# A decoder layer's opening: x tiles loaded behind the key weight tile, norms in two parts and further ahead

### What does this kernel compute?

```python
def rmsnorm(x, g):
    y = x * lax.rsqrt(jnp.mean(x * x, axis=-1, keepdims=True) + EPS)
    return y * g

mod = silu(c) @ w_ada + b_ada                       # (B, 6D)
sh1, sc1, gt1, sh2, sc2, gt2 = split(mod, 6)
h = rmsnorm(x, g_norm_mix) * (1.0 + sc1) + sh1
x = x + gt1 * mixer(h, ...)      # h @ w_in gives conv inputs, q, k, v, o, gates i and f, merge gates
h = rmsnorm(x, g_norm_ffn) * (1.0 + sc2) + sh2
x = x + gt2 * conv_ffn(h, ...)
return rmsnorm(x, g_final)
# in the mixer: a chunkwise mLSTM; its matrix state C_t = f_t C_{t-1} + i_t k_t v_t^T
# runs over all earlier positions of the sequence
```

### What was edited?

Seven things are altered. SyncE waits for the fifth weight tile (the key tile) instead of the third before it asks for x tiles 4 and up. A norm is issued in two parts, ScalarE's and VectorE's, which `norm_upto` places separately. A schedule by key projection sets how far ahead each part stands, and ScalarE's part runs up to 13 tiles ahead of the projection. Four more places, `xfr`, hold front tiles 4 to 7. All but the last front tile are normed, in ScalarE's part, within the prefix's loop. The front loop issues what is left of them. Two of the four units of stage 0's key projection stand in the prefix's gate chain instead of in the stage's.

```diff
--- before.py
+++ after.py
@@ -275,6 +275,7 @@
         nsb = at("F", 16384, [128, 512])
         shn = [at("F", 18432 + i * 2048, [128, 512]) for i in range(2)]
         bkbc = at("E", 3 * 2048, [128, 512], BF16)
+        xfr = [at("E", 8192 + i * 2048, [128, D], BF16) for i in range(4)]
 
 
         r_wslot = RL("wslot", NSLOT)
@@ -654,24 +655,46 @@
             i = xbuf[n]
             assert XQ["held"][i] == n
             p = xseq[n][1]
-            norm_to(xt[i][0:p, :], [r_xt[i]], dst[0:p, :], r_dst, p)
+            yield from norm_parts(xt[i][0:p, :], [r_xt[i]], dst[0:p, :], r_dst, p)
             del XQ["held"][i]
             ask_x()
 
-        def xprefix(c):
-            norm_x(c, xnp[c], r_xnp[c])
+        front_tiles = []
+        r_xfr = RL("xfr", 4)
+
+        def x_tile(n):
+
+            if n < NPF:
+                return norm_x(n, xnp[n], r_xnp[n])
+            f = n - NPF
+            t_, r_ = (xnb[f], r_xnb[f]) if f < 4 else (xfr[f - 4], r_xfr[f - 4]) if f < 8 else (xnb[0], r_xnb[0])
+            front_tiles.append((t_, r_, xseq[n][1]))
+            return norm_x(n, t_, r_)
+
+        XN = {"a": 0, "b": 0, "gen": {}}
+
+        def norm_upto(na, nb):
+
+            while XN["a"] < na or XN["b"] < nb:
+                if XN["b"] < nb and XN["b"] < XN["a"]:
+                    next(XN["gen"].pop(XN["b"]), None)
+                    XN["b"] += 1
+                else:
+                    g_ = x_tile(XN["a"])
+                    next(g_)
+                    XN["gen"][XN["a"]] = g_
+                    XN["a"] += 1
 
         S.dma("pool", bvbc[:], brow_d[:, 512:1536].partition_broadcast(128), writes=[r_bv])
         ask_x(4)
         if plan is not None:
-            k_, v_ = r_wslot[W["slot_of"][2]].w
+            k_, v_ = r_wslot[W["slot_of"][4]].w
             S._wait("sp", {k_: v_})
         ada_cols(2)
         ada_cols(3)
         ada_cols(0)
         ask_x()
-        for c in range(4):
-            xprefix(c)
+        norm_upto(4, 4)
         ada_cols(1)
         gain(G1, r_G1, 8, PC_GMIX)
 
@@ -694,25 +717,14 @@
                  reads=[r_bank[b], r_bk], writes=[r_kwp[c]])
             gate_mm(src, r_src, c, o, p, GBK)
 
-        front_tiles = []
-
-        def front_norm(f):
-            j = state["xnb"]
-            state["xnb"] = (j + 1) % 4
-            norm_x(NPF + f, xnb[j], r_xnb[j])
-            front_tiles.append((xnb[j], r_xnb[j], xseq[NPF + f][1]))
-
         tgroup(0)
-        for g in range(4):
-            for i in range(4):
-                if g < 3:
-                    xprefix(g * 4 + 4 + i)
-                elif i < 3:
-                    front_norm(i)
-                if g < 3 and i == 3:
-                    tgroup(g + 1)
-                kproj(g * 4 + i)
-            if g == 1:
+        for c in range(NPF):
+            ahead = (0, 1, 1, 1, 1, 2, 2, 3, 3, 4, 4, 5, 5, 6, 7, 8)[c]
+            norm_upto(min(c + 5 + ahead, NPF + 8), min(c + 5 + ahead // 2, NPF + 8))
+            if c in (3, 7, 11):
+                tgroup(c // 4 + 1)
+            kproj(c)
+            if c == 7:
                 allow_w(6, r_xt[xbuf[13]])
         gate_evac(graw, r_graw, GBK, 0, NPF - 1, 128)
         gate_evac(graw, r_graw, GBK, NPF - 1, NPF, PLAST)
@@ -1281,16 +1293,18 @@
         for g in range(3):
             S.reuse(r_h0[g], r_xt[6:10])
         for g in range(3):
-            tiles, front_tiles = front_tiles[0:3], front_tiles[3:]
-            if g == 0:
-                front_norm(3)
+            if g < 2:
+                norm_upto(NPF + 8, NPF + 6 + g * 2)
+            else:
+                norm_upto(NPF + 9, NPF + 9)
+            tiles = front_tiles[g * 3:g * 3 + 3]
             transp(tiles, hT, LAY[0][0][g * 3][0], r_h0[g], G1, r_G1, SH1)
-            for f in range(g * 3 + 4, min(g * 3 + 7, 9)):
-                front_norm(f)
+            if g == 1:
+                norm_upto(NPF + 9, NPF + 9)
         allow_w(1 << 30, r_xt[xbuf[NPF + 8]])
         stage_gates(0, r_h0)
         r_pre = r_xnp + r_kwp + [r_bk]
-        hooks0 = {"B": r_kwp, "C": r_xt[2:6], "D": r_xnp, "E": r_xnp + [r_bk], "F": [r for i in range(2) for r in r_hTp[i]]}
+        hooks0 = {"B": r_kwp, "C": r_xt[2:6], "D": r_xnp, "E": r_xnp + [r_bk] + r_xfr, "F": [r for i in range(2) for r in r_hTp[i]]}
         r_h1 = new_h("h1_", LAY[1][2])
 
         def during_down(olds):
@@ -1326,7 +1340,8 @@
         _, evq, evk, rd_h, ones_v, vproj = next(gen)
         tbs0 = LAY[0][1]
         si_q = load_w("in", IN_Q)
-        interleave(gates_prefix(NPF), [(lambda h=h: proj(si_q, h * 128, hT, rd_h, tbs0, evq(h))) for h in range(4)])
+        interleave(gates_prefix(NPF), [(lambda h=h: proj(si_q, h * 128, hT, rd_h, tbs0, evq(h))) for h in range(4)]
+                   + [(lambda h=h: proj(si_k, h * 128, hT, rd_h, tbs0, evk(h))) for h in range(2)])
         free_w(si_q)
 
 
@@ -1377,7 +1392,7 @@
 
         cur_v = [load_w("in", IN_V), load_w("in", IN_V + T)]
         ones_v()
-        units = [(lambda h=h: proj(si_k, h * 128, hT, rd_h, tbs0, evk(h))) for h in range(4)]
+        units = [(lambda h=h: proj(si_k, h * 128, hT, rd_h, tbs0, evk(h))) for h in range(2, 4)]
         units += [unit_state] + [(lambda c=c: vproj(c, cur_v)) for c in range(9)]
         interleave(gates_stage(9, True), units)
         free_w(si_k, *cur_v)
```

### What does the profiler show before the change?

The page is one execution under the profiler, slowest core; times in us unless marked ns, Lnnn a source line. Parts: engine busy times, 40 slices in busy tenths (PEclk is TensorE's granted clock), DMA queues, the critical chain, the costliest instruction groups (busy, mean ns, idle before and its releaser), DMA issues.

```text
span 1378.8 us, 21313 instructions; the slowest of 8 cores (1367.7 to 1378.8 us)
## 1 busy us (share of the span) xinstructions
PE 1252.0 (91%) x7525; PEld 688.8 (50%) x7662; DVE 710.2 (52%) x1371; ACT 531.7 (39%) x1013; POOL 67.4 (5%) x103
## 2 busy tenths in 40 slices
PE   0677999987889999999978999988999999999997
PEld 0345455665656655666634444444444444444443
DVE  0474332576833356566664423378733366655534
ACT  2464122654512225444423231465521145554202
POOL 1000000000000000000000000000000000000000
PEclk9997999999999999999999999999999999999999
DMA  9967024266593466333353682505346074423503
GB/s 177 232 180 129 18 39 75 53 117 110 94 206 55 84 124 122 62 62 59 58 111 82 166 154 51 103 1 92 88 96 114 14 148 92 83 40 64 106 0 123
DMA packets 35128, 130.38 MB, mean 95 GB/s; under 512 B 2764, under 2 KB 3020, under 8 KB 35024
## 3 DMA queue, kind: packets, MB, share of 16 engines
q0 software_dynamic: 24944, 93.74, 39.7%
q1 hardware_dynamic: 10080, 35.27, 7.7%
HBM read 214.34 MB, written 8.39 MB: 162 GB/s over the span
## 4 chain that ended last, share of the span: by engine, by line
PE 73%; DVE 10%; ACT 6%; issue 6%; DMA 4%; DVEq 0%; POOL 0%; ACTq 0%; SPq 0%; POOLq 0%
PE psum L508 46%; PE psum L1256 10%; PE psum L793 4%; PE psum L1111 4%; PE psum L1346 2%; DMA wslot<-w_ada 2%; DVE arena L1184 2%; PE psum L691 2%; DMA arena<-xin 2%; DVE arena L1192 1%; ACT arena L1181 1%; PE psum L484 1%; DVE C L869 1%; DVE wslot L1205 1%; ACT sqj L433 1%
## 5 line engine op out<-in xcount | busy, mean ns | idle before, releaser
L508 PE MATMUL psum<-arena,wslot 128*128 128x512 bf16 (+1 forms) x4542 | 818.6, 338 | 20.6 <-DVE arena L1192 4.0
L508 PEld LDWEIGHTS psum<-arena,wslot 128*128 128x128 bf16 x4640 | 451.2, 98 | 372.8 <-issue 30.2
L1256 PE MATMUL psum<-wslot,arena 128*128 128x512 bf16 x688 | 155.3, 384 | 7.5 <-DVE wslot L1205 4.9
L1184 DVE SCALAR_TENSOR_TENSOR arena<-arena,pcol_t 128x1028 f32<-128x1028 f32 (+1 forms) x88 | 113.2, 1286 | 52.3 <-ACT arena L1181 47.0
L1256 PEld LDWEIGHTS psum<-wslot,arena 128*128 128x128 bf16 x704 | 69.0, 99 | 92.3 <-issue 13.2
L1067 ACT ACTIVATE arena<-psum,pcol_t 128x512 bf16<-128x512 f32 (+1 forms) x80 | 47.9, 602 | 162.0 <-PE psum L508 160.9
L433 ACT ACTIVATE sqj<-arena 128x1024 bf16<-128x1024 f32 (+1 forms) x49 | 51.6, 1054 | 141.3 <-DVE arena L1259 99.5
L1186 ACT ACTIVATE arena<-arena 128x1028 f32<-128x1028 f32 (+1 forms) x44 | 46.6, 1059 | 121.4 <-DVE arena L1184 121.4
L1071 DVE TENSOR_TENSOR arena<-psum,arena 128x512 f32<-128x512 f32 (+1 forms) x40 | 23.4, 585 | 72.2 <-PE psum L508 71.2
L1111 PE MATMUL psum<-wslot,arena 128*128 128x512 bf16 (+1 forms) x265 | 59.7, 379 | 0.5 <-DVE arena L492 0.2
L793 PE MATMUL psum<-wslot,arena 128*128 128x512 bf16 (+1 forms) x266 | 58.7, 379 | 0.4 <-issue 0.2
(11 more groups left out here) (176 smaller groups left out, 1088.4 us busy)
## 6 DMA issues: line engine op xcount, KB each, us to landing
wslot<-w_in POOLq DMA_DIRECT2D x32, 1024.0 KB, 10.6
arena<-xin SPq DMA_DIRECT2D x32, 512.0 KB, 15.2
wslot<-w_ada POOLq DMA_DIRECT2D x12, 1024.0 KB, 12.9
wslot<-w_up_a POOLq DMA_DIRECT2D x10, 1024.0 KB, 9.4
wslot<-w_up_g POOLq DMA_DIRECT2D x10, 1024.0 KB, 12.2
wslot<-w_down POOLq DMA_DIRECT2D x8, 1024.0 KB, 8.4
y<-arena SPq DMA_DIRECT2D x16, 512.0 KB, 2.7
xt<-xin SPq DMA_DIRECT2D x15, 512.0 KB, 5.0
```

Source lines behind the costliest of these rows:

```text
L508: S.op("pe", lambda e: e.matmul(psum[:, b, 0:n], lhsT=wv[:, k, wcol0:wcol0 + 128], rhs=src[:, k, t0:t0 + n], start=(k == 0), stop=(k == 7) ...
L1184: S.op("dve", lambda e: e.scalar_tensor_tensor(out=t3[:, T0:NT], in0=a_s[:, s_ + T0:s_ + NT], scalar=pcol[:, cw + s_:cw + s_ + 1], in1=t3[ ...
L1256: S.op("pe", lambda e: e.matmul(psum[:, b, :], lhsT=act_t[jj][:, t0:t0 + 128], rhs=wv[:, jj % 8, :], start=(jj == 0), stop=(jj == NFF - 1) ...
```

### What were the times without the change?

| what | number |
|---|---|
| median of three runs | 1385.5 us (1382.64 to 1572.88) |
| the profiled execution | 1380.06 us, span 1378.8 us |
| spans of the eight cores | 1367.7 to 1378.8 us |
| PE, DVE, ACT busy | 91%, 52%, 39% of the span |
| GpSimd's queue (weights) | 93.74 MB, 39.7% of 16 engines' span |
| SyncE's queue (x, y) | 35.27 MB, 7.7% of 16 engines' span |
| 15 to 30 us | PE busy 1.99 us, DMA 179 GB/s |
| 50 to 60 us | PE busy 7.83 us, DMA 316 GB/s |
| 100 to 110 us | PE busy 3.67 us, granted clock 0.50 |
| 110 to 120 us | PE busy 9.76 us, granted clock 0.55 |
| 170 to 200 us | PE busy 29.24 us, granted clock 1.00 |
| PE's waits for norms into xnb, 0 to 130 us | 8.1 us in 4 waits |

### What was expected?

TensorE was taken to wait for transfers and norms in the first 137 us and be nearly always busy afterwards, so savings reach the end. 2.4 + 2 + 8.1 + 3 + 3.3 = 18.8 us, from 1384 to 1365 us, range 1357 to 1374.

### What happened to the run time?

Change in run time: -0.3%.

| | before | after |
|---|---|---|
| median | 1383.83 us | 1379.86 us |
| lowest | 1382.64 us | 1377.01 us |
| ratio, with its 95% interval | | 0.997 (0.9958 to 0.9981) |
| span of the profiled execution | 1378.8 us | 1375.6 us |
| mean of the eight cores' spans | 1374.8 us | 1370.6 us |

The change is 4 us faster, where 18.8 us were forecast; the time lies outside the range. In some executions of every kernel the cores of one die run at a lower clock: the ratios leave these out, the medians do not, and the profile of `e5_evictions_first` is such an execution and is read on cores 4 to 7 alone.

What follows compares the result with a forecast made beforehand.

Steps and rivals of the forecast that it cites:

- the key weight tile ahead of the x tiles: Opening: with x tiles held back, key tile lands near 44.4, second transpose group starts near 57.5 instead of 59.94; 2.4 us.
- waits of TensorE between the transpose groups: Key projections: split norms remove waits of about 1.5 us in front of the third and fourth transpose groups; 2 us.
- waits for front norms: Between last key projection and first query projection: with front tiles normed ahead, the waits for norms go; 8.1 us.
- clock in the front and the first query matmuls: Clock stays up: some 2 us in the first query matmuls, about 1 us in transposes and gate columns; 3 us.
- two key units in the gate chain, with clock: Gate chain: key units fill the 2.3 us wait, the 2.1 us wait behind stays; with 1 us of clock, 3.3 us.
- strongest counter-case: Held-back x starves norms ahead of evictions in ScalarE's queue; each transpose group waits 5 us, 1390 us; over 2% slower 0.02.

Runs made afterwards that it cites:

- e5_evictions_first: Changed kernel with no front-tile norm ahead of the fourth transpose group's evictions, and norms of front tiles 6 to 8 moved between front groups' evictions; ratio 0.9949.

### Why was the prediction wrong by 15 us?

The forecast was 18.8 us from five terms; 4 us came. The traces give what came of each term up to the first value projection (187.5 us before, 184.2 us after; means of eight cores, one execution of each kernel):

| term of the forecast | forecast, us | came, us |
|---|---|---|
| the key weight tile ahead of the x tiles | 2.4 | -0.3 |
| waits of TensorE between the transpose groups | 2 | -2.5 |
| waits for front norms | 8.1 | 4.5 |
| clock in the front and the first query matmuls | 3 | 1.9 |
| clock ahead of that, in the key projections and their transposes | not in the sum | -4.0 |
| two key units in the gate chain, with clock | 3.3 | 3.7 |
| sum | 18.8 | 3.3 |

The first row is the 3.3 us by which the key tile came earlier, less the 3.6 us by which the wait at the second group grew. The clock's 1.9 us are 1.8 us of work between the last key projection and the first query projection, and 0.1 us in the first group of query matmuls (5.35 to 5.26 us). That the -4.0 us are the clock's is read from the granted clock, which was lower in that stretch; the waits that came before it brought a part of it on, so the rows are not independent of each other.

**The main cause.** The step that failed is that the split norms were given only their gain, though they put the squares of the front tiles into ScalarE's queue ahead of the evictions that TensorE needs next. In the fourth transpose group TensorE waited 4.65 us for these evictions (mean over eight cores, 3.7 to 6.5), and it came back at the lower clock, where 8 matmuls took 3.62 us for 1.89 us. The key projections ended at 100.3 us instead of 93.5 us: 6.8 us lost. From there to the first query projection it took 12.7 us instead of 19.0 us: 6.3 us won. Net 0.5 us, the wrong way. With the front tiles' squares put behind the fourth group's evictions, this wait was gone on all cores, the work in the key projections took 40.7 us instead of 43.2 us, and they ended at 91.5 us. The Trainium skill, "PSUM — Partial Sum Buffer", section "Engine vs sequencer instructions", states that ScalarE's, VectorE's and GpSimd's queues are strict FIFO. The trace agrees: the evictions began at 87.92 us, behind four squares, with the transposes issued from 81.60 us.

The squares' waits for x tiles that had not landed are only part of this, 3.21 us on the slowest core; the squares' own time does the rest. This wait is the largest single step, but not the whole miss, and in the time alone it does not show: with it gone the ratio was 0.997 (0.9941 to 0.9999), for 0.997 (0.9958 to 0.9981). With it gone the first query projection began at 108.0 us, and with the norms of front tiles 6 to 8 moved as well at 106.6 us: 4.5 and 5.9 us earlier than in the kernel before, where the terms up to that point promised 13.5 us (2.4, 2, 8.1 and 1 of clock). In the last of these kernels TensorE waited 2.4 to 3.7 us for evictions behind squares whose tiles had all landed.

**The key tile first, forecast 2.4 us: nothing.** The tile did land 3.3 us earlier (mean of the cores), but the second transpose group needs x tiles 4 to 7, which now came behind it, and TensorE waited 5.2 us there instead of 1.6 us: the group started at 60.4 us on the slowest core, for 59.9 us before. The forecast had tile 7 at 55 us; its square, right after landing, ran at 57.38 us. Weight tiles alone came 7.2 and 7.0 us apart in that execution, not 6.2, so the key tile came 1.6 us later than forecast, and the squares of tiles 4 to 7 ran at 49.43, 53.07, 55.64 and 57.38 us, 2.7 us apart instead of 2. With x asked for early again and the rest of the change left in, the ratio was 0.9963, against 0.997 with the key tile first. The wait only changed its name from weight tile to x tile.

**Waits between the groups, forecast 2 us: won and overrun.** In the third group the wait of 1.5 us was gone (0.47 us in its place); in the fourth the 1.5 us for a multiply were replaced by 4.65 us for an eviction. The prediction saw that squares run ahead of evictions, but named it only as its strongest counter-case, through transfers, and did not place each square against the landing of its x tile and against the next eviction.

**Front norms, forecast 8.1 us: 4.5 us.** The waits between the last key projection and the first query projection fell from 8.1 to 3.6 us. What remained was a wait of 2.8 to 3.8 us for the last front tile, whose square stands behind an earlier group's evictions; the forecast took it for gone. The sum also set the saving off from an unchanged end of the key projections, and that end had moved.

**The clock, forecast 3 us and 1 us.** The 1 us for the transposes and gate columns of the front came: their work fell from 10.9 to 9.1 us, with the granted clock from 100 to 110 us at 0.85 instead of 0.51 (means of the cores). The 2 us for the first query matmuls did not: on the slowest core of each kernel 24 took 5.39 us instead of 5.66 us for 23, and the granted clock from 110 to 120 us was 0.59 after and 0.55 before. And the lower clock came earlier as well: 0.83 from 80 to 100 us on the slowest core, for 0.96 before. Over the whole of the key projections the same instructions took 43.2 us instead of 39.2 us, 4.0 us that the forecast did not have. The Trainium skill, "TensorE: Matmul & The Clock Gate", section "What's actually happening", says that the gate is set by how busy TensorE has been and falls to 1.2 GHz when it idles. The trace agrees: the granted clock was 0.50 from 89.2 to 92.8 us, right behind the 5.47 us wait.

**The key units in the gate chain, forecast 3.3 us with 1 us of clock: 2.1 to 3.7 us, and all of the gain that the metric can tell from zero.** With them taken out and all the rest left in, the ratio was 0.9997 (0.9986 to 1.0007). With them alone on the kernel before it was 0.9985 (0.9975 to 0.9994); the mean of the eight cores' spans fell by 3.6 us there. Their mechanism was right: the 2.3 us wait is gone, the one behind it is still there at 1.7 us. The 1 us of clock is not seen in the rows: behind the wait four matmuls of the passes took 1.91 us in both kernels, where four later ones took 1.03 us. Some 1 us of the 3.7 us has no cause that was shown.

**What stays of the idea.** With the norms of front tiles 6 to 8 moved behind the first front group's evictions as well, the ratio was 0.9949 (0.9931 to 0.9967), some 7 us, of which the units are 2 to 4. The rest of the front's gain may not be had by order alone: ScalarE has 21 squares to make behind the first four, at 1.34 us each some 28 us, in the same 60 us in which it makes the evictions. This is an estimate, and no run tests it.

### What carries over to other kernels?

Running a stage ahead in an in-order queue costs the next eviction behind it the whole of the work put ahead, and the wait for its data on top; before moving it, set each piece against the landing of its input and against the next eviction behind it. Data that has landed is not enough. A term saved behind a point counts only if that point stays where it is, so follow the milestones in between in the new trace. Where two transfers share full DMA engines, and the work behind needs both, as here the key tile and x tiles 4 to 7, their order may change only which of the two is waited for; where a serial chain leaves an engine idle, independent work that it has to do anyway was the safe gain here.

### What did the runs show of the hardware that was not expected?

On the slowest core the third weight tile came 6.2 us behind the second in the profile before and 7.2 us in the one after, with nothing changed ahead of it; over the eight cores of the profile before this gap runs from 5.97 to 6.94 us. Spacing read from one core of one execution does not carry a term of 2 us.

Where no square waits for its x tile any more, ScalarE and VectorE are the next to fill up in this stretch. The windows of the kernel with the front tiles' squares behind the fourth group's evictions, core 0 (stretch, length; busy time and count of PE, PEld, DVE, ACT, POOL; granted clock, DMA share, GB/s):

```profile
60.00:80.00 20.00, 19.41 (x177) 10.92 (x176) 16.04 (x31) 12.66 (x27) 0.76 (x1) 0.94 0.90 230
80.00:100.00 20.00, 16.97 (x157) 11.29 (x154) 17.41 (x36) 17.27 (x37) 2.82 (x4) 0.91 0.75 208
```

From 80 to 100 us ScalarE and VectorE are both busy for over 17 of 20 us, though their shares of the whole span are 39% and 52%.
